# Weight runs of 8 KB, gate2 loaded behind two FFN chunks, and a last FFN chunk in plain fp32

## The diff under test

The host lays out `w_ada`, `w_in` and `w_out` so that each partition of a piece reads 8 KB in one run (before: 4 KB, and 2 KB for the halves of a last piece). A second ring, `ring2`, holds v = 1. The loads of `w_ada` for v = 2, 3, 4 come behind `w_out`, and their folds later in DVE's order; six of eight folds take 1024 columns in one instruction instead of two of 512. The gate1 row sums come behind the output projection. Gate2 is loaded behind the gate-up weights of chunks 0 and 1, its row sums stand at chunks 3 and 4, and the down weights of chunk j are loaded behind the gate-up weights of chunk j + 2. `down(j)` is issued a turn later. The last chunk is not split: it takes one plain fp32 matmul where three fp32r ones stood. At the end DVE reads the product from PSUM, without ACT's copy.

```diff
+        ring2 = place("ring2", [P, PIECES, 2, D], C_AT)
...
+        def ring_of(v):
+            return (ring2, ring_in[1], 16) if v == 1 else (ring, ring_in[0], 16 * max(v, 1))
+        LAST = NCH - 1
+        GATE_AT = (3, 4)
...
+            def load_ada(v):
+                buf, landed, _ = ring_of(v)
+                before_it = 0 if v == 2 else v - 1
+                for i in range(PIECES):
+                    if v >= 2:
+                        sp.wait_ge(fold_done, folded(before_it, 2 * i + 1, NH - 1))
+                    sp.dma_start(buf[:, i], w_ada[v, i]).then_inc(landed[i], 16)
...
             load_ada(0)
             load_ada(1)
-            for j in range(NB):
-                sp.dma_start(win[:, j], w_in[j]).then_inc(win_in[j], 16)
-
-                if j % 2 and j // 2 < PIECES:
-                    load_ada(2, j // 2, j // 2 + 1)
+            for j in range(NB // 2):
+                sp.dma_start(win[:, 2 * j:2 * j + 2], w_in[j]).then_inc(win_in[j], 16)
             sp.dma_start(wpl[:, :, :], w_pool).then_inc(pool_in, 16)
+
+            sp.wait_ge(fold_done, folded(1, KT - 1, NH - 1))
+            for i in (2, 3, 0, 1):
+                sp.dma_start(wo[:, 2 * i:2 * i + 2, :], w_out[:, 2 * i:2 * i + 2, :]).then_inc(wo_in[i], 16)
+            load_ada(2)
             load_ada(3)
-            sp.dma_start(wo[:, KT // 2:, :], w_out[:, KT // 2:, :]).then_inc(wo_pool_in, 16)
-            for n in range(NH):
-                load_ada(4, n, n + 1)
-                sp.dma_start(wo[:, 0:KT // 2, half(n)], w_out[:, 0:KT // 2, half(n)]).then_inc(wo_attn_in[n], 16)
-            load_ada(4, NH)
-            for j in range(NCH):
+            load_ada(4)
...
+            load_gu(0)
+            load_gu(1)
             load_ada(5)
+            for j in range(2, NCH):
+                load_gu(j)
+                load_d(j - 2)
+            load_d(NCH - 2)
+            load_d(LAST)
...
             gu_high(0, 1)
             for j in range(NCH):
-                if j + 1 < NCH:
+                if j + 1 < LAST:
                     gu_high(j + 1, 0)
+                gate(j)
+                if j + 1 < LAST:
                     gu_high(j + 1, 1)
-                d_high(j)
-                gate(j)
+                if j in GATE_AT:
+                    gate_rows(1, GATE_AT.index(j))
                 act_high(j)
-
-            for n in range(NH):
-                a.wait_ge(last_ps, n + 1)
-                a.activation(ffn_sb[:, half(n)], bank(B_DOWN[n]), ACT.Copy).then_inc(ffn_kept, 1)
+                if 1 <= j:
+                    d_high(j - 1)
...
+            def fold(v, k, h=None):
+
+                buf, in_, landed = ring_of(v)
                 i = k // 2
-                a, w = acc[:, v % 2, half(h)], ring[:, i, k % 2, half(h)]
+                cs = slice(0, D) if h is None else half(h)
+                a, w = acc[:, v % 2, cs], buf[:, i, k % 2, cs]
...
                 for k in range(first, end):
-                    for h in range(NH):
-                        fold(v, k, h)
+                    fold(v, k)
...
-            folds(2)
-            for h in range(NH):
-                last_folds(2, h)
-
...
-            folds(3, 0, 3)
...
-            folds(3, 3)
+            folds(2)
             for h in range(NH):
-                last_folds(3, h)
-            folds(4, 0, 4)
-
-            v_.wait_ge(half_done, NH)
+                last_folds(2, h)
+            folds(3, 0, 2)
+
             v_.wait_ge(rsm_done, 1)
             for n in range(NH):
                 v_.wait_ge(oa_ps, n + 1)
...
                 v_.wait_ge(base_done, n + 1)
                 v_.tensor_tensor(x_sb[:, half(n)], x_sb[:, half(n)], sq2[:, half(n)], ALU.add).then_inc(x1_done, 1)
-                if n == 0:
-                    fold(4, 4, 0)
-                    fold(4, 4, 1)
-            folds(4, 5)
+            folds(3, 2)
+            for h in range(NH):
+                last_folds(3, h)
+            folds(4)
             for h in range(NH):
                 last_folds(4, h)
...
+                if j < 3:
+                    folds(5, 2 * j, 2 * j + 2)
+                if j == 2:
+                    for h in range(NH):
+                        last_folds(5, h)
+                if j < LAST:
+                    act_low(j)
+
+            v_.wait_ge(half_done, 2 * NH)
             for n in range(NH):
-                v_.wait_ge(ffn_kept, n + 1)
-                v_.wait_ge(half_ps, NH + n + 1)
-                link(v_.tensor_tensor(ffn_sb[:, half(n)], bank(B_ROWS[1][n]), ffn_sb[:, half(n)], ALU.mult))
-                v_.tensor_tensor(x_sb[:, half(n)], x_sb[:, half(n)], ffn_sb[:, half(n)], ALU.add).then_inc(out_done, 1)
+                v_.wait_ge(last_ps, n + 1)
+                link(v_.tensor_tensor(acc[:, 0, half(n)], bank(B_DOWN[n]), gbc[:, half(n)], ALU.mult))
+                v_.tensor_tensor(x_sb[:, half(n)], x_sb[:, half(n)], acc[:, 0, half(n)], ALU.add).then_inc(out_done, 1)
...
                     last = pe.matmul(bank(B_OA[n]), aTg[:, r, :], wo[:, r, half(n)], start=r == 0, stop=r == QPK - 1)
                 last.then_inc(oa_ps, 1)
-            sum_columns(3)
+
+            pe.wait_ge(grow_in, 16)
+            pe.wait_ge(mod_done, 1 + NH)
+            pe.wait_ge(ssm_done, 1)
+            for n in range(NH):
+                sum_rows(2, 0, n)
...
+                if j == LAST:
+                    pe.wait_ge(gu_in[s][h], 16 * (j // SLOTS + 1))
+                    for k in range(h * KT // 2, (h + 1) * KT // 2):
+                        last = pe.matmul(bank(B_GU[j % 3]), h2f[:, k, :], gu_raw[s][:, k, :], start=k == 0, stop=k == KT - 1)
+                    if h == 1:
+                        last.then_inc(gu_ps, 1)
+                    return
...
+            def last_down():
+                pe.wait_ge(acthi_done, NCH)
+                for f in range(2):
+                    pe.wait_ge(last_d_in[f], 16)
+                    for n in range(NH):
+                        last = pe.matmul(bank(B_DOWN[n]), act_f[:, f, :], d_raw[LAST % SLOTS][:, f, half(n)], start=False,
+                                         stop=f == 1)
+                        if f == 1:
                             last.then_inc(last_ps, 1)
...
+                if j in GATE_AT:
+                    n = GATE_AT.index(j)
+                    if n:
+                        pe.wait_ge(half_done, NH + n)
+                    sum_rows(5, 1, n)
+                if j >= 1:
+                    down(j - 1)
+            last_down()
...
-    win = A(wi.reshape(kt, P, -1, P).transpose(2, 1, 0, 3))
+    win = A(wi.reshape(kt, P, -1, 2, P).transpose(2, 1, 3, 0, 4))
+    ada = np.asarray(w_ada)[0].reshape(kt // 2, 2, P, 6, D).transpose(3, 0, 2, 1, 4)
+    ada = A(ada[list(ADA)])
```

More of the change, by code:

```diff
@@ L86, in build_program @@
     NH = D // HALF
-    NB = w_in.shape[0]
+    NB = 2 * w_in.shape[0]
     QB = 2
@@ L93, in build_program @@
     E = HALO + P
-    assert D == KT * P and w_in.shape[2] == KT and NB == PB + NP and NH == 2
+    assert D == KT * P and w_in.shape[3] == KT and NB == PB + NP and NH == 2
     rel_dram = nc.dram_tensor("rel_scratch", (NQ, CHUNK, 3 * CHUNK), F32, kind="Internal").ap()
@@ L121, in build_program @@
         RING_AT = BASE + PERM + SLOTS * SLOT
[L124 to L128, removed]
+        h2_hi, h2_lo, gbc, h2f, silu, act, act_hi, act_lo, act_f = row_of(
+            BASE, SHARED, ("h2_hi", [P, KT, P], F32R), ("h2_lo", [P, KT, P], F32R), ("gbc", [P, D], F32),
+            ("h2f", [P, KT, P], F32), ("silu", [P, FC], F32), ("act", [P, 2, FC], F32), ("act_hi", [P, 2, 2, P], F32R),
+            ("act_lo", [P, 2, 2, P], F32R), ("act_f", [P, 2, P], F32))
+        aT, yT, sqm, xn2, sq2, aTg = row_of(
             BASE, SHARED, ("aT", [P, QPK, P], F32), ("yT", [P, NP, P], F32), ("sqm", [P, 2, QPK, P], F32),
-            ("xn2", [P, D], F32), ("sq2", [P, D], F32), ("h2f", [P, KT, P], F32), ("aTg", [P, QPK, P], F32))
+            ("xn2", [P, D], F32), ("sq2", [P, D], F32), ("aTg", [P, QPK, P], F32))
         (ident, ones, heads2, col, x_sb, grow, acc,
@@ L192, in build_program @@
         B_X2T = (0, 2)
-        B_ROWS = ((1, 5), (1, 5))
+        B_ROWS = ((1, 5), (1, 1))
         B_GU, B_AT, B_DOWN = (4, 7, 5), (0, 2), (3, 6)
@@ L198, in build_program @@
             sem(n) for n in ("cols_in", "ident_in", "x_before_in", "inv_in", "table_in", "x_in", "grow_in", "pool_in"))
[L199 to L203, removed]
+        ring_in = [[sem(f"ring{r}_in{i}") for i in range(PIECES)] for r in range(2)]
+        win_in = [sem(f"win_in{j}") for j in range(NB // 2)]
+        wo_in = [sem(f"wo_in{i}") for i in range(KT // 2)]
         gu_in = [[sem(f"gu_in{s}{h}") for h in range(2)] for s in range(SLOTS)]
         d_in = [sem(f"d_in{s}") for s in range(SLOTS)]
+        last_d_in = [sem(f"last_d_in{f}") for f in range(2)]
         out_sem = sem("out_sem")
@@ L211, in build_program @@
             sem(n) for n in ("rel_ps", "rel_done", "rel_out", "bias_in", "bias_done"))
```

(128 more changed lines are left out.)

22 lines of the change are left out of this document (8 added, 14 removed).

## The computation

```python
mod = silu(c) @ w_ada + b_ada                      # 1 x 6144: shift1, scale1, gate1, shift2, scale2, gate2
h = rmsnorm(x, norm1_gain) * (1 + scale1) + shift1   # x is 1024 x 1024
proj = h @ w_in                                    # 1024 x 1280: q 512 | k 128 | v 128 | p 512
attn = sliding_window_attention(q, k, v, ...)      # chunks of 64, window 128, 8 heads, 2 kv heads, sinks, T5 bias
pool = multiscale_pool(p, w_pool, pool_scale)      # windows 2, 4, 8, 16
x = x + gate1 * (concat(rmsnorm(attn), rmsnorm(pool)) @ w_out)
h2 = rmsnorm(x, norm2_gain) * (1 + scale2) + shift2
x = x + gate2 * ((silu(h2 @ w_gate) * (h2 @ w_up)) @ w_down)   # d_ff 2816; all float32
```

## Where the time went without the edit

| | before |
|---|---|
| time, median of 3 runs | 247.15 us (247.09 to 247.45) |
| profiled execution, span of the slowest core | 245.6 us (cores: 237.7 to 245.6) |
| PE, DVE, ACT, POOL busy | 186.7, 158.6, 95.1, 90.9 us |
| DMA packets | 17707, 71.76 MB, 13339 of them under 8 KB |
| mean DMA rate over the span | 292 GB/s |
| chain that ended last, by engine | PE 34%, DMA 33%, DVE 15%, issue 8%, ACT 5% |

### Profiler output for the unedited kernel

The page is one execution under the profiler, slowest core; times in us unless marked ns, Lnnn a source line. Parts: engine busy times, 40 slices in busy tenths (PEclk is TensorE's granted clock), DMA queues, the critical chain, the costliest instruction groups (busy, mean ns, idle before and its releaser), DMA issues.

```text
span 245.6 us, 2744 instructions; the slowest of 8 cores (237.7 to 245.6 us)
## 1 busy us (share of the span) xinstructions
PE 186.7 (76%) x802; PEld 141.8 (58%) x802; DVE 158.6 (65%) x208; ACT 95.1 (39%) x122; POOL 90.9 (37%) x55
## 2 busy tenths in 40 slices
PE   0474205996959889557559999999999999995692
PEld 0043205995959354124557887877877877773270
DVE  1168386832628798286579277577568569569964
ACT  2610000101000770211549669658657667570010
POOL 0100000000080634720460845965874764659100
PEclk9999999999788999967556999999999999999659
DMA  5999999999999999999995759899999999999002
GB/s 128 319 337 241 334 311 323 301 336 312 362 315 327 307 289 332 297 347 332 342 354 231 286 188 391 272 323 352 328 320 344 348 339 339 341 318 305 31 4 85
DMA packets 17707, 71.76 MB, mean 292 GB/s; under 512 B 1594, under 2 KB 2778, under 8 KB 13339
## 3 DMA queue, kind: packets, MB, share of 16 engines
q1 hardware_dynamic: 16352, 70.83, 87.1%
q10 hardware_dynamic: 1340, 0.76, 1.2%
HBM read 70.66 MB, written 0.92 MB: 291 GB/s over the span
## 4 chain that ended last, share of the span: by engine, by line
PE 34%; DMA 33%; DVE 15%; issue 8%; ACT 5%; POOL 2%; SPq 2%; DVEq 0%; ACTq 0%; POOLq 0%
DMA ring<-w_ada 16%; DMA win<-w_in 9%; PE ps L912 8%; DMA wo<-w_out 8%; PE ps L914 7%; PE ps L913 7%; DVE gu_lo L698 6%; ACT gu_hi L422 4%; DVE acc L557 3%; PE ps L897 3%; PE ps L810 3%; PE ps L757 2%; POOL rsqk L475 1%; DVE h2f L684 1%; PE ps L936 1%
## 5 line engine op out<-in xcount | busy, mean ns | idle before, releaser
L557 DVE SCALAR_TENSOR_TENSOR acc<-ring,cact,acc 128x512 f32<-128x512 f32 x84 | 66.8, 845 | 21.6 <-DMA ring<-w_ada 20.4
L528 POOL TENSOR_TENSOR d_lo<-d_raw,d_hi 128x1024 fp32r<-128x1024 f32 x22 | 63.3, 2899 | 38.2 <-ACT d_hi L434 38.2
L698 DVE TENSOR_TENSOR gu_lo<-gu_raw,gu_hi 128x2048 fp32r<-128x2048 f32 x21 | 53.9, 2602 | 14.0 <-ACT gu_hi L422 14.0
L422 ACT ACTIVATE gu_hi<-gu_raw 128x2048 fp32r<-128x2048 f32 x22 | 41.3, 1909 | 4.0 <-DMA gu_raw<-w_gu 4.0
L912 PE MATMUL ps<-gu_hi,h_hi 128*128 128x512 f32 x88 | 37.2, 423 | 4.5 <-DVE h_lo L691 2.6
L914 PE MATMUL ps<-gu_hi,h_lo 128*128 128x512 f32 x88 | 35.5, 403 | 0.0
L913 PE MATMUL ps<-gu_lo,h_hi 128*128 128x512 f32 x88 | 35.4, 403 | 0.0
L749 PE MATMUL ps<-ones,acc 128*128 128x1 f32 x64 | 12.5, 323 | 15.7 <-DVE acc L557 15.7
L912 PEld LDWEIGHTS ps<-gu_hi,h_hi 128*128 128x128 f32 x88 | 17.2, 195 | 10.7 <-issue 7.6
L749 PEld LDWEIGHTS ps<-ones,acc 128*128 128x128 f32 x64 | 12.5, 296 | 16.6 <-issue 16.6
L434 ACT ACTIVATE d_hi<-d_raw 128x2048 fp32r<-128x2048 f32 x11 | 20.9, 1904 | 0.0
(11 more groups left out here) (148 smaller groups left out, 242.9 us busy)
## 6 DMA issues: line engine op xcount, KB each, us to landing
gu_raw<-w_gu SPq DMA_DIRECT2D x22, 1024.0 KB, 13.0
ring<-w_ada SPq DMA_DIRECT2D x18, 1024.0 KB, 16.0
d_raw<-w_d SPq DMA_DIRECT2D x11, 1024.0 KB, 9.4
ring<-w_ada SPq DMA_DIRECT2D x12, 512.0 KB, 17.8
win<-w_in SPq DMA_DIRECT2D x10, 512.0 KB, 18.5
wo<-w_out SPq DMA_DIRECT2D x1, 2048.0 KB, 21.9
wo<-w_out SPq DMA_DIRECT2D x2, 1024.0 KB, 19.2
x_sb<-x SPq DMA_DIRECT2D x1, 512.0 KB, 5.9
```

Of the source, the lines that this page charges most:

```text
L422: a.activation(gu_hi[s][:, ks, :], gu_raw[s][:, ks, :], ACT.Copy).then_inc(guhi_done, 1)
L528: g_.tensor_tensor(d_lo[s][:, f, :], d_raw[s][:, f, :], d_hi[s][:, f, :].bitcast(F32), ALU.subtract).then_inc(dlo_done, 1)
L557: ins = v_.scalar_tensor_tensor(out=a, in0=w, scalar=cact[:, 2, k:k + 1], in1=a, op0=ALU.mult, op1=ALU.add)
L698: v_.tensor_tensor(gu_lo[s][:, ks, :], gu_raw[s][:, ks, :], gu_hi[s][:, ks, :].bitcast(F32), ALU.subtract).then_inc(gulo_done, 1)
```

## A guess before measuring

The prediction took the kernel as bound by its one queue of weights almost to the end. Queue end at about 223 us plus 9 us gave 232 us of span; 1.5 us more of time gave 233 us, range 225 to 242.

## Measured

Run time went up by 33.0%.

| | before | after |
|---|---|---|
| time, median | 247.12 us (247.05 to 247.45) | 328.12 us (328.0 to 331.44) |
| profiled execution, span | 245.6 us | 326.5 us (time 328.0) |
| ratio of the times | | 1.330 (95% interval 1.323 to 1.337) |

The kernel is a third slower: 81 us were lost where 14 us of gain were forecast. In some executions, three of the four of experiment 6 among them, the cores of one die show a lower clock than the others and the time is some per cent longer, so such executions are left out where two kernels are compared. The page of the changed kernel has these lines for the slices, the packets and the groups; the last columns of a group are busy us and mean ns of one, then the engine's idle time before the group and what ended it.

A forecast was written before the change was run, and what follows sets the result against it.

The forecast's parts named there:

- Gate2's folds and row sums inside the FFN: End of kernel: 9 us instead of 25.8 remain behind the last weights, about 17 us gained; queue ends about 223 us.
- Some 8 us of idle queue in front of the FFN: Before the FFN: v = 4 loads stall behind out projection, gate1 rows and POOL's serial products, 8 us of idle queue.
- Longer runs lift the rate from 328 towards 342 GB/s: Early weight loads: longer runs may raise the queue's rate, worth about 4 us on some 30 MB.
- 14 folds of 1024 columns at 1.8 us each: DVE after the residual add: about 14 folds remain, some 1.8 us each, so the FFN starts little earlier.
- Two to four plain fp32 matmuls at about 0.8 us each: End, behind the last weights: these matmuls, priced from 6.34 us for eight, plus gate, add and store, 9 us.
- four bias matmuls: End of the kernel before: 3.71 us in all, within the exposed 25.8 us after gate2's weights land.
- the strongest way to the other side: FFN starts 12 us later after serial v = 3, 4 folds, last chunk at low clock: 249 us; slower overall 0.05.

The follow-up runs named there:

- experiment 6: Changed kernel with ACT's and DVE's FFN order put back, v = 3 folded early, gate2's folds spread over chunks 0 to 7, row sums at 8 and 9: 264.13 us.

## Afterwards

### Why the prediction was wrong

**The main cause.** Half of the 81 us, between 247.1 and 328.1, was lost because ACT's copy of the down weights (`d_hi`) was put behind the silu and the evacuation of the transposed activations (`act_hi`), in an engine whose trace shows its entries one behind the other in the order of the program. In the chunk at 255 us ACT waited 9.4 us for PE's transposition before it could reach a copy whose weights had been issued 39 us earlier; POOL's low part (`d_lo`) waited for the copy, and PE's down product for POOL. Most chunks paid 1.9 + 6.7 us in series, the interval from one chunk's `act_hi` to the next went from 9.0 to 15 us or more, PE idled 45.1 us in all, and its granted clock fell to 0.74 in the loop (200 to 240 us), where it had been 0.96. With the copy alone moved ahead of the silu in the changed kernel the time fell by 40.9 us, to 287.2, and PE's wait for `d_lo` was gone. With only that copy moved behind, the old kernel rose by 51.2 us, to 299.6 (one execution). So it is enough alone to make the loop slow, and it is half of the measured loss. The other half is a first `act_hi` 11 to 13 us later and the first four intervals, which with the copy moved ahead still took 72 us for 35; some 10 us of gain at the end stand against it. The Trainium skill, "PSUM — Partial Sum Buffer", section "Engine vs sequencer instructions", says that ScalarE's, VectorE's and GpSimdE's queues are strict FIFO; the trace agrees, as the copy at 255.40 us started right behind the `act_hi` of 255.12 and not when its weights had landed.

**Gate2's folds and row sums inside the FFN, behind the last weights 9 us instead of 25.8, a gain of 17 us; the queue ends at about 223 us.** This is the step that failed. It priced what left the end and nothing of what it did to the loop: the queue was taken to set the FFN's pace as before, though the change reordered ACT, DVE and PE in it. The last weights landed at about 300 us (issued at 295.7, 4.4 us on the way), not at 223, and 26 us followed them, not 9, as the copy, the low part and the down product of chunk 9 were still to come. Besides the copy above, two things of gate2 stood in the loop. Its row sums stood on ACT ahead of `act_hi`, behind the next chunk's gate-up on PE: in the changed kernel `act_hi` of chunk 3 started 5.4 us after its transposition was done, and the two intervals that have these sums were 20.6 and 20.5 us where the ones behind them were 15.2 and 15.5. Its folds stood on DVE in front of the next chunk's `gu_lo`. In a kernel with the copies of ACT and DVE moved ahead again in the loop and v = 3 folded early, 13.6 us of folds in a row were part of an interval of 26.9 us; with the folds spread over eight chunks and the row sums moved to chunks 8 and 9, that interval was 10.0 us and the profiled execution 260.2 us where it was 279.3. That pair differs in chip and clock too (0.92 for 0.81 on the slowest core), and folds and row sums moved together; by the traces 6.3 us of the interval were the row sums. The second halves of `gu_hi` and `gu_lo` had been moved behind the silu and the gating; put back ahead of them, with `d_hi` between silu and evacuation, they made chunk 2's interval 10.2 us for 16.8. A gain at the end was there, but smaller than forecast and hidden: from chunk 9's `act_hi` to the end took 26.6 us before and 27.4 us in the changed kernel, but 17.0 us once the copy alone was moved ahead, 9.6 us less than before.

**Some 8 us of idle queue in front of the FFN, which starts little earlier than before.** The mechanism was seen, the size was a third of it. From 75 to 115 us the queue was busy for 0.45 of the time at 155 GB/s, where before it was 0.99 at 318; that is 40 x 0.55 = 22 us idle. The first `act_hi` of the FFN came 11.4 us later, not earlier. With all of v = 3 folded ahead of the residual add the time fell by 13.6 us in one kernel (from 287.2) and by 15.2 us in another (from 294.1). The gate1 rows and POOL's products in series were foreseen, and they stand in the chain of the changed kernel:

```profile
104.86 0.60 ACT gbc L431
105.72 1.27 POOL share L538
107.13 1.25 POOL x_sb L539
108.38 1.23 POOL share L538
109.66 0.43 issue
110.09 1.28 POOL x_sb L539
```

**Longer runs lift the rate from 328 towards 342 GB/s, about 4 us.** They did not: with 3467 packets under 8 KB for 13339, the rate of the saturated stretch from 35 to 75 us was 328 GB/s both times.

**14 folds of 1024 columns at 1.8 us each.** Too dear: one took 1.29 us beside an idle POOL, where two halves took 1.5. This term erred against the kernel and could not save the sum.

**Two to four plain fp32 matmuls at about 0.8 us each, as 6.34 us for eight, and "four bias matmuls".** Both readings count rows of the profile as matmuls. By the kernel's text the eight rows are four matmuls and the four rows two, so 6.34 us is 1.6 us a matmul, at a granted clock of 0.60 in that stretch (107 to 114 us). At full clock a plain matmul took 0.86 us, so 0.8 came out near the truth by luck.

**The FFN starts 12 us later and the last chunk runs at the low clock: 249 us, the strongest way to the other side.** The late start came (11 us), but the last chunk's gate-up ran at the upper clock, four matmuls in 3.6 us. The way that decided, the order of ACT in the loop, was not among the rivals, and the range of 225 to 242 us had no room for it.

### What to carry to other kernels

When work moves on one engine of a pipelined loop, write down for each engine its list in one turn and ask of every entry what the entry ahead of it waits for: a copy whose data has landed must not stand behind a wait for the engine that will need it, and an evacuation that the next product needs must not stand behind sums that nobody needs before the end. A helper's row in the profile that idles for another helper (POOL for ACT, 38 us before) is slack as long as its product is early, and becomes the loop when the order turns. Work brought into a loop to shorten the end needs a place in each engine's list in pieces no longer than the slack of one turn.

### What the runs showed of the hardware

- Plain fp32 matmuls were no saving on TensorE here. The four of a half chunk of gate-up took 3.43 us at full clock, 0.86 each; the twelve fp32r ones they stand for take 12 x 0.23 = 2.8 us. What they save is the splitting on ACT, DVE and POOL. Each of the four leaves two rows, hence x8. From the chain of the kernel with the orders mended and gate2's folds spread:

```profile
235.45 3.43 PE ps L930 x8
```

- A VectorE operation with two SBUF inputs and POOL's subtraction held each other up. In the changed kernel `d_lo` took from 2.34 to 4.41 us and `gu_lo` from 2.28 to 4.11 us; the long ones lie over one another:

```profile
244.26 4.39 POOL L552 TENSOR_TENSOR d_lo<-d_raw,d_hi 128x1024 fp32r<-128x1024 f32 x1
246.71 4.09 DVE L718 TENSOR_TENSOR gu_lo<-gu_raw,gu_hi 128x2048 fp32r<-128x2048 f32 x1
```

  `d_lo` ended at 248.65 us and `gu_lo` 2.15 us later, about what `gu_lo` takes alone. Gate2's folds beside POOL took 3.08 us where they take 1.29 alone. The Trainium skill, "SBUF — State Buffer", section "SBUF: two separate sides", tells of one port pair shared by DVE and GpSimd and locked for a whole instruction; the durations agree with it.

- In the two kernels with ACT's and DVE's order put back but gate2's folds still together, the granted clock was at neither of the two levels while PE was busy without a gap. A window of the one with v = 3 folded early:

```profile
220.00:240.00 20.00, 20.00 (x80) 16.61 (x79) 10.81 (x9) 12.69 (x12) 10.33 (x4) 0.81 0.79 285
```

  Its matmuls came every 0.26 us, for 0.23 at full clock, and its intervals were 9.7 us. The kernel with `d_hi` alone moved ahead, on another chip, had 1.00 at a busy share of 0.93 (18.64 of 20 us), and the one with the folds spread, on a third chip, 1.00 with PE busy for all of 220 to 240 us. The Trainium skill, "TensorE: Matmul & The Clock Gate", Part 1, tells of a peak-current limit that takes a die to 13/16 of the clock; 0.81 agrees with that. Why these two kernels met it and the others did not stays open.
